# The first two projection tiles by phases, and the third tile's weights rounded earlier

## What was changed

It changes two places. On TensorE the two first tiles are written out by phases. Seven fillers stand ahead of them in place of eleven. All rounded-by-rounded products of a tile come first, each waiting only for its rounded block, then those with low weights, and last those with low input; tile 1's first phases are put between parts of tile 0's last. There are 48 matmuls as before, on the same operands, into the same two banks. Both banks' `free` waits now stand ahead of everything. On ScalarE the rounding of tile 2's weights moves from behind the eighth square to behind the third.

```diff
             w.wait_ge(sem["const"], 32)
-            fill(11, "x")
-            whole("k", 0, X=XR)
-            whole("k", 1, X=XR)
+            fill(7, "x")
+            k0, k1 = ps("k", 0), ps("k", 1)
+            for use in (k0, k1):
+                w.wait_ge(use.free, use.n)
+
+            def rounded(t, use, ks):
+                w.wait_ge(sem["gr_hi"], t + 1)
+                for k in ks:
+                    w.wait_ge(sem["hn_hi"], k + 1)
+                    e.matmul(use.ap, GH[t][:, k, :], rawH[:, k, :], start=k == 0, stop=False)
+
+            def low_weights(t, use, ks):
+                w.wait_ge(sem["gr_lo"], t + 1)
+                for k in ks:
+                    e.matmul(use.ap, GL[t][:, k, :], rawH[:, k, :], start=False, stop=False)
+
+            def low_rows(t, use, ks):
+                for k in ks:
+                    w.wait_ge(*lows["raw", k])
+                    m = e.matmul(use.ap, GH[t][:, k, :], rawL[:, k, :], start=False, stop=k == 7)
+                    if k == 7:
+                        m.then_inc(use.full, 1)
+
+            rounded(0, k0, range(6))
+            low_weights(0, k0, range(2))
+            rounded(0, k0, (6,))
+            low_weights(0, k0, (2, 3))
+            rounded(0, k0, (7,))
+            low_weights(0, k0, range(4, 8))
+            rounded(1, k1, range(8))
+            low_rows(0, k0, range(4))
+            low_weights(1, k1, range(8))
+            low_rows(0, k0, range(4, 8))
+            low_rows(1, k1, range(8))
+            t_next[0] = 2
             sums_by_token("x", NM)
...
             split_to(1)
             for k in range(8):
                 square_row("x", k, hT[:, k, :], L)
-            split_to(2)
+                if k == 2:
+                    split_to(2)
             root(ps("x"), "x", D, early=False)
```

## The program it belongs to

```python
h = jnp.concatenate([meta, x], axis=1)              # 528 x 1024
hn = rms_norm(h, attn_norm[i])                      # per token: h * rsqrt(mean(h*h) + eps) * gain
proj = h @ w_in                                     # in fox_mixer, h is hn; 1024 x (4*1024 + 16)
q, k, v, gate, f_logit = jnp.split(proj, [D, 2 * D, 3 * D, 4 * D], axis=-1)
k = rms_norm(k.reshape(B, L, FOX_HEADS, FOX_HEAD_DIM), k_gain)
```

## Where the time went without the edit

| what | value |
|---|---|
| time, median of 3 runs | 2430.62 us (2425.63 to 2430.71) |
| the profiled execution, its own time | 2430.75 us |
| its span in the profile | 2428.9 us |
| TensorE matmul busy | 2278.6 us (94% of the span) |
| TensorE weight loads busy | 1416.1 us (58%) |
| VectorE busy | 1048.8 us (43%) |
| ScalarE busy | 726.0 us (30%) |
| GpSimd busy | 785.0 us (32%) |
| the chain that ended last | DMA 25%, PE 14% of the span |

### Profiler output for the unedited kernel

How to read it: one execution, slowest core, us unless ns; L and a number is a source line. 1 busy time by engine, 2 the same in 40 slices (tenths; PEclk the granted TensorE clock), 3 DMA queues, 4 the chain that set the end, 5 groups by cost and what they waited for, 6 DMA issues and landing times. The chain is left out here.

```text
span 2428.9 us, 26235 instructions
## 1 busy us (share of the span) xinstructions
PE 2278.6 (94%) x10596; PEld 1416.1 (58%) x10596; DVE 1048.8 (43%) x1730; ACT 726.0 (30%) x1166; POOL 785.0 (32%) x491
## 2 busy tenths in 40 slices
PE   8999999999999999999999999888888888889887
PEld 6676578888887787777777873232222322323223
DVE  6666654443456999646675233111111111111112
ACT  5435643212333332567674221000000000000001
POOL 3345654544653443433236521111111111011100
PEclk9999999999999999999999999999999999999999
DMA  4222243544545333243345269999999999999996
GB/s 161 99 101 70 94 140 117 196 137 164 184 122 139 78 96 109 77 167 118 130 156 204 104 263 411 425 424 423 426 424 425 426 426 425 427 425 426 426 426 269
DMA packets 175417, 598.76 MB, mean 247 GB/s; under 512 B 18098, under 2 KB 96946, under 8 KB 149696
## 3 DMA queue, kind: packets, MB, share of 16 engines
q1 hardware_dynamic: 156000, 564.39, 59.7%
q10 hardware_dynamic: 8704, 24.22, 2.6%
q0 software_dynamic: 10592, 8.46, 1.1%
HBM read 593.19 MB, written 28.97 MB: 256 GB/s over the span
## 5 line engine op out<-in xcount | busy, mean ns | idle before, releaser
L2919 POOL TENSOR_TENSOR ring_r<-ring,ring_r 128x1024 fp32r<-128x1024 f32 (+2 forms) x215 | 515.0, 2402 | 651.0 <-ACT ring_r L1544 651.0
L857 PE MATMUL ps<-r,ring_r 128*128 128x512 f32 x1512 | 605.2, 400 | 3.6 <-POOL ring_r L2919 1.4
L859 PE MATMUL ps<-r,ring_r 128*128 128x512 f32 x1512 | 590.1, 390 | 0.0
L858 PE MATMUL ps<-r,ring_r 128*128 128x512 f32 x1512 | 589.8, 390 | 0.0
L1555 ACT ACTIVATE arena<-ps 128x512 f32<-128x512 f32 (+4 forms) x200 | 150.5, 761 | 1047.6 <-PE ps L1420 853.8
L1420 PE MATMUL ps<-arena 128*64 128x512 f32 x672 | 323.4, 638 | 65.6 <-DMA arena<-in_w 65.3
L1418 PE MATMUL ps<-arena 128*64 128x512 f32 x672 | 331.0, 642 | 1.2 <-DMA arena<-in_w 1.2
L1544 ACT ACTIVATE ring_r<-ring 128x1024 fp32r<-128x1024 f32 x220 | 222.8, 1015 | 348.6 <-PE ps L859 192.0
L857 PEld LDWEIGHTS ps<-r,ring_r 128*128 128x128 f32 x1512 | 282.8, 187 | 75.1 <-issue 10.2
L3024 POOL DMA_INDIRECT y_d<-arena,cbm x64 | 63.7, 995 | 805.9 <-DVE arena L2872 537.7
L858 PEld LDWEIGHTS ps<-r,ring_r 128*128 128x128 f32 x1512 | 282.8, 187 | 64.7 <-issue 6.0
(11 more groups left out here) (377 smaller groups left out, 2561.7 us busy)
## 6 DMA issues: line engine op xcount, KB each, us to landing
arena<-in_w SPq DMA_DIRECT2D x105, 2048.0 KB, 35.4
ring<-in_w SPq DMA_DIRECT2D x86, 2048.0 KB, 37.0
ring<-in_w_ada SPq DMA_DIRECT2D x12, 2048.0 KB, 7.8
ring<-in_ffn_w_in SPq DMA_DIRECT2D x22, 1024.0 KB, 7.6
ring<-in_w_in SPq DMA_DIRECT2D x40, 512.0 KB, 6.4
ring<-in_w_in SPq DMA_DIRECT2D x8, 2048.0 KB, 9.1
ring<-in_fox_w_in SPq DMA_DIRECT2D x7, 2048.0 KB, 8.4
arena<-acs_d SPq DMA_DIRECT2D x16, 512.0 KB, 3.6
```

Source lines behind the costliest of these rows:

```text
L857: e.matmul(out, wh[:, k, :], X.hi[:, k0 + k, :], start=first and k == 0, stop=False)
L858: e.matmul(out, wh[:, k, :], X.lo[:, k0 + k, :], start=False, stop=False)
L859: m = e.matmul(out, wl[:, k, :], X.hi[:, k0 + k, :], start=False, stop=last and k == nk - 1)
L2919: e.tensor_tensor(GL[t], grans[t][1], GH[t].bitcast(F32), ALU.subtract).then_inc(sem["gr_lo"], 1)
```

## On the chip

The kernel needs nearly the same time, 0.16% more.

The changed kernel takes 2432.84 us (median of 22 runs, 2429.91 to 2437.06); the kernel before, beside it, 2429.90 us (22 runs, 2425.63 to 2432.66). The ratio is 1.0016, with a 95% interval of 1.0010 to 1.0022: slower by 2.9 us from median to median and 3.9 us by the ratio, which is 0.16%; the interval ends at 0.22%. The profiled execution took 2432.11 us with a span of 2430.2, against 2430.75 and 2428.9. In its profile everything up to the fillers starts 0.16 us earlier than in the one of before; take that off when marks are compared.

What follows compares the result with a forecast made beforehand. Bound: TensorE's list, then the experts' transfers, shifts handed on one for one. Late adds +0.6 and clock +1.7 made +2.3 us on 2430.75, 2433.05; the median 0.13 lower, so 2432.9 us, range 2428.2 to 2435.0.

Steps and rivals of the forecast that it cites:

- Fillers and phases: TensorE's start: shorter filler and reordered tiles 0 and 1 would let it be through at about 24.3 us.
- The slip of the adds: VectorE's adds of squares, held up through GpSimd's early low weights, would end 2.2 us late, at 26.85 us.
- The hedge: If GpSimd came later and met VectorE's adds, they would pay; slip bounds 0 to 2.36 + 0.2 us.
- The late adds at tile 2: TensorE would idle 2.6 us ahead of the sums and start tile 2 at 28.85 us, +0.6 us.
- The clock: TensorE's clock would fall at tile 2 for 3.5 us at half rate, +1.7 us (bounds 0 to 5.2).
- Late adds with the clock up: Rival at tile 2: adds late but TensorE's clock stays up, +0.6 us, 2431.2 us; chance 0.22.
- Adds that don't slip: Rival: GpSimd's work and the adds pass each other, tile 2 at 26.7 us, -1.55 us, 2429.1; chance 0.15.
- A fall of ten microseconds: Rival at tile 2: half rate for 10.3 us plus late adds, +5.8 us, 2436.4 us; chance 0.05.
- the whole shift is lost before the experts' transfers: Rival: an unseen slack ahead of the experts' transfers takes up the slips, no change, 2430.6 us; chance 0.08.

Runs made afterwards that it cites:

- filler in the gap: Changed kernel with five more fillers on TensorE between tile 1 and the sums; 2431.32 us, ratio 1.0009 to the kernel before.
- rounding behind the fifth square: Changed kernel with tile 2's weights rounded behind the fifth square and not the third; 2436.20 us in one run.
- the sums spread out: Kernel with the sums inside tile 2, but sums in four groups, spread moved into tile 3, tile 3's weights rounded ahead of the root; 2433.14 us, ratio 1.0019.
- early rounding alone: Kernel before with only tile 2's weights rounded behind the third square, TensorE's list unchanged; 2433.66 us, ratio 1.0017.
- twenty fillers more: Kernel before with 31 fillers in place of eleven; 2436.18 us, ratio 1.0034.
- phases alone: Changed kernel with tile 2's weights rounded behind the eighth square again, phases and seven fillers kept; 2432.91 us, ratio 1.0016.
- sums inside tile 2: Changed kernel with the sums issued between blocks 3 and 4 of tile 2; three calls: 2428.50, 2428.11 and 2429.16 us, ratios 1.0000, 1.0002 and 1.0001.
- seven fillers alone: Kernel before with seven fillers in place of eleven and nothing else; 2429.39 us in one run.

## Afterwards

### Why the prediction was right, and which of its sizes was off

**The place and the mechanism** were the ones forecast. The change releases GpSimd early, GpSimd and VectorE exclude each other, the adds come late, TensorE idles ahead of the sums, and its clock falls. Each half of it has been taken away by itself: without the early rounding the sums start at 24.78 us; with work in the gap the clock stays up and the spread is 2.9 us earlier. With the sums moved so that there is no gap at all, the whole loss goes, also at the end (2428.70 us on average, against 2433.34 in the changed kernel). But taking away the early rounding alone leaves a second gap, ahead of tile 2's low weights, and the kernel as slow. So what the slow kernels with the phases share in their marks is idle time around the sums; the early rounding is one of two ways to it.

**Fillers and phases.** Forecast: fillers' end at 12.05 us, six matmuls up to 14.3, low input 7 holding TensorE for 0.4 us, its end at 24.3. In the profile: 11.92, 14.34, 0.17 us, 24.4.

**The slip of the adds.** Forecast 2.2 us from the earlier trace rows, the end at 26.85 us. Measured: 2.0 us on the profile's own marks, 2.17 with the 0.16 us of the start; the end at 26.67. The hedge, that adds would pay like the low input, was tested and holds (2.45 us for one add). The Trainium skill says that a VectorE instruction with two SBUF inputs contends with a GpSimd instruction that reads SBUF (SBUF — State Buffer, Who interferes with whom). The trace with that add agrees: 2.45 us beside GpSimd's 2.36, and 0.71 without.

**The late adds at tile 2.** Forecast +0.6 us. The idle time is 2.35 us and the sums start 0.57 us late with the start's 0.16 added. With filler in the gap the whole first part is 0.65 us late. Right.

**The clock** is the term that was mis-sized. Forecast +1.7 us, from one fall of 3.5 us. In the changed kernel's profile the fall lasts 6.8 us and begins within the sums: they take 0.78 us more to tile 2 (2.73 against 1.95), and tile 2 takes 2.40 us more to the spread (6.63 against 4.23), together 3.2 us. The kernel with the rounding behind the fifth square fell as long. I had priced it by a shorter one though the earlier trace rows showed that they come in several lengths. Why it was long here isn't shown. The idle time doesn't settle it: behind 2.56 us of it, at 56 us of the sums spread out, the fall lasted 3.4 us, and at the place of the earlier trace rows, behind 0.70 us, 6.8 us in the kernel with the rounding behind the fifth square.

Nor was a fall certain. The place of the earlier trace rows comes again in the changed kernel, with the same idle time and the same sums, and the clock stayed up (the second row has its granted clock, 1.00):

```profile
1287.12 1.93 PE L906 MATMUL ps<-consts_sb,scr 128*128 128x1 f32 x16 [0.68 <-DVE scr L2140]
...
1288.90:1292.40 3.50, 3.08 (x13) 1.00 0.27 61
```

In six of the twelve profiles it fell there, in six it didn't. In the first tiles the difference is clearer. All four profiles in which TensorE idled around the sums or, with the early rounding alone, 1.81 us inside tile 0 had a fall; of the eight others one had. So the direction of this term was well founded; that the one profile of the changed kernel shows a fall of this length is in part chance.

**The sum.** +2.3 us was forecast, 2432.9; the median came at 2432.84, +2.9 us against the runs beside it, +3.9 by the ratio, whose interval of 2.4 to 5.3 us just leaves out +2.3. The profile's first 36 us say +3.75 us (0.57 + 0.78 + 2.40), for an execution with a long fall; the closeness of the absolute number is partly luck, since the runs beside it have a median 0.7 us below the three that it was added to.

**The rivals.** Late adds with the clock up (+0.6) is the filler kernel's first part and not what the changed kernel did. Adds that don't slip are excluded by every profile with the early rounding. A fall of ten microseconds didn't come. That the whole shift is lost before the experts' transfers is excluded by twenty fillers more.

**What stays open.** The kernels with the phases are slower at the end than their first 36 us say. By ratio and by the profile's spread: filler in the gap +2.2 us against +0.65, phases alone +3.9 against +1.35, sums inside tile 2 0 against -2.06. Behind 36 us their lists are those of the kernel before, and twenty fillers more show no such remainder (+8.3 against +7.56, in an interval 6.6 us wide). The intervals of the first two would just bear chance; that of the sums inside tile 2, over 35 runs, doesn't hold -2. Each spread is from one execution; the clock's falls and the meeting at 983 us differ in others, and whether a shift of the start makes them likelier or rarer was not tested. The twelve profiles say how much the falls weigh: from the spread to the first transfer of the experts they took 1349.8 to 1355.0 us, 10.2 to 20.5 us of it at the low clock; with half of that taken off, 1343.0 to 1346.3 are left. So most of that scatter is falls, and the stage behind it scatters by itself (1040.9 to 1045.6 us). Why the kernels with the phases end late was not settled.

### What to carry to other kernels

Before work for a GpSimd instruction is released earlier, look at what VectorE does at that time: if it is a chain without gaps on operands in SBUF, it can be delayed by nearly the whole length of GpSimd's instruction (2.0 us of 2.36 here), and the question is who waits for that chain. A gain in front of a wait that ends elsewhere is only a longer wait, and on TensorE a longer wait can cost twice, because dense work behind it may run at half rate; a few useless matmuls in the gap are cheaper. Effects of 2 us in a kernel of 2430 are read in the marks of the stage, and only with dozens of runs in the total.

### What the runs showed of the hardware

- The clock's falls differ where the lists are the same. At the start, sums of 1.95 us without idle time ahead had no fall behind them in the kernel before, twenty fillers more, filler in the gap and the three profiles of sums inside tile 2, and one of some 3.4 us in the kernel with seven fillers. The meeting of VectorE and GpSimd at 983 us differs too: TensorE waited 0.99 to 1.02 us ahead of the sums there in six profiles (the kernel before, phases alone, early rounding alone, filler in the gap, rounding behind the fifth square and the first call of sums inside tile 2), and not at all in the other six. The clock fell behind the sums in all of the first six and in none of the others. Executions of one kernel spread over 4.6 to 9.5 us where it ran ten times or more, and both kinds of chance have their part in it.
- The end of the slow start of the clock also differs: the fourteen passes of seven fillers took between 4.88 us (sums inside tile 2, third call) and 5.76 us (seven fillers alone).
- Who loses between GpSimd and VectorE isn't fixed. With GpSimd's two instructions back to back VectorE got one in between, at 16 us as at 37 us (5.38 and 5.19 us for the two, in place of 4.7). But at 985 us of the changed kernel GpSimd started into a VectorE chain without gaps and got its turn only at the chain's end: 6.20 us for 2.36 us of work. The starts of the rows don't tell who gets through: GpSimd's lies 0.03 us ahead of a VectorE instruction's there (985.39 and 985.42 us), and 0.04 us ahead in the kernel before (982.28 and 982.32 us), where GpSimd got its turn after one VectorE instruction. In all profiles with the early rounding VectorE was the one that lost at 18.8 us.
